# A two-block transformer kernel: norms handled tile by tile, norm evictions split between two engines, and one load of row constants moved

## The edit

The roots of the first block's norms are taken in two steps: one for all tiles but the last, one for the last. In layer 1's first norm the sums of squares of tiles 0 and 1 are taken inside the expert stage, and tiles 0 to 2 are scaled by VectorE ahead of the last tile's add. TensorE transposes all but the last tile into the ring's four banks first and adds the last tile's columns afterwards. The evictions with shift and scale go to VectorE for even columns and to ScalarE for odd ones. Each layer norm is done tile by tile: ScalarE takes one root per tile and scales nothing, and VectorE applies mean, root and row constants with two operations per tile. In the last three chunks of each feed-forward the down products of tile 1 are put off by one step. The loads of `lnrow` and `borow` are issued ahead of the load of the recurrent gates' weights (`wg`, which stands between the third and the fourth load of `lru_in`).

```diff
             for it in pl.items:
+                if it is pl.lru.wg:
+                    sp_e.wait_ge(x_new, XNEW["exp", 1])
+                    sp_e.dma_start(lnrow[:, :, :, :].rearrange("p i g d -> p (i g d)"),
+                                   w["lnrow"].partition_broadcast(P)).then_inc(rows_in, 16)
+                    sp_e.dma_start(borow, w["lru_b_out"].partition_broadcast(P)).then_inc(rows_in, 16)
                 for old in it.before.values():
                     release(old)
...
-                if it.kind == "lru_out" and it.i == 0:
-
-                    sp_e.wait_ge(x_new, XNEW["exp", 1])
-                    sp_e.dma_start(lnrow[:, :, :, :].rearrange("p i g d -> p (i g d)"),
-                                   w["lnrow"].partition_broadcast(P)).then_inc(rows_in, 16)
-                    sp_e.dma_start(borow, w["lru_b_out"].partition_broadcast(P)).then_inc(rows_in, 16)
...
             def norm_transposes(g0, base, n):
+                pe.wait_ge(xn_ready, base + n - 1)
+                for j in range(RING):
+                    claim(g0 + j)
+                    for t in range(n - 1):
+                        transpose(bank(g0 + j)[:, t * P:(t + 1) * P], xn[:, t, j * P:(j + 1) * P])
                 pe.wait_ge(xn_ready, base + n)
                 for j in range(DC):
-                    claim(g0 + j)
-                    for t in range(n):
+                    if j >= RING:
+                        claim(g0 + j)
+                    for t in range(n - 1 if j < RING else 0, n):
                         last = transpose(bank(g0 + j)[:, t * P:(t + 1) * P], xn[:, t, j * P:(j + 1) * P])
...
-                        for t in range(2):
-                            for h in range(2):
-                                last = mm(wbank(f.down + t)[:, h * 512:(h + 1) * 512],
...
+                        if i < FJ - 3:
+                            down(f, i, 0)
+                            down(f, i, 1)
+                        elif i == FJ - 3:
+                            down(f, i, 0)
+                        elif i == FJ - 2:
+                            down(f, i, 0)
+                            down(f, i - 1, 1)
+                        else:
+                            down(f, i, 0)
+                            down(f, i - 1, 1)
+                            down(f, i, 1)
...
+            def norm(g0, tiles, before, buf, l, which, ahead=0):
+
+                for a, b in ((ahead, tiles - 1), (tiles - 1, tiles)):
+                    need(squares(a, b, before, buf))
+                    a = 0 if b < tiles else a
+                    A(ss[:, 4 + a:4 + b], ss[:, a:b], ACT.Sqrt, scale=1.0 / D, bias=K("eps")).then_inc(std_ready, 1)
+                for j in range(1, DC, 2):
+                    g = g0 + j
+                    filled(act, g)
+                    for st in range(tiles // 2):
+                        ins = A(hT[:, j, st * SEQ:(st + 1) * SEQ], bank(g)[:, st * SEQ:(st + 1) * SEQ], ACT.Identity,
+                                scale=amod[:, l, which, j, st:st + 1],
+                                bias=mod[:, l, 3 * which * DC + j, st:st + 1])
+                    ins.then_inc(ring_free[g % RING], 1)
...
                     head_pairs(act, t, n, weights)
+                    if l == 0 and 1 <= t < n - 1:
+                        squares(t - 1, t, XNEW["exp", 0] - 4, None)
...
             def layer_norm(i):
-                act.wait_ge(stat_ready, STAT["ln", i])
-                A(lrs[:, :], lmv3[:, :, 1], ACT.Sqrt, bias=K("ln_eps")).then_inc(std_ready, 1)
-                act.wait_ge(lnb_ready, i + 1)
                 for t in range(2):
-                    A(x[:, t, :], x[:, t, :], ACT.Identity, scale=lrs[:, t:t + 1], bias=lnb[:, t:t + 1])\
-                        .then_inc(ln_scaled, 1)
+                    act.wait_ge(stat_ready, STAT["ln", i] + t + 1)
+                    A(lrs[:, t:t + 1], lmv3[:, t, 1:2], ACT.Sqrt, bias=K("ln_eps")).then_inc(std_ready, 1)
...
-                v = scales(l, 0)
-                need(v)
-                norm(s.norm1, 4, l, 0)
+                if l == 0:
+                    need(scales(l, 0))
+                    norm_rows(0, 3, l, 0)
+                norm_rows(3, 4, l, 0)
+                norm_columns(s.norm1, 4, l, 0)
...
                 for t in range(n):
                     add_to_x(s.out + t, t, xtmp[:, t % 2, :])
-                norm(s.norm2, n, l, 1)
+                norm_rows(0, n - 1, l, 1)
+                norm_rows(n - 1, n, l, 1)
+                norm_columns(s.norm2, n, l, 1)
...
+                if l == 0:
+                    norm_rows(0, n - 1, 1, 0)
                 add_to_x(s.exp + n - 1, n - 1, ytmp)
...
                     for h in range(2):
                         v = did(V.bn_stats(lst[:, 12 * t + 6 * h:12 * t + 6 * h + 6],
                                            x[:, t, h * 512:(h + 1) * 512]))
-                need(v)
-                for t in range(2):
-                    ins = V.bn_aggr(lmv3[:, t, :], lst[:, 12 * t:12 * t + 12])
-                ins.then_inc(stat_ready, 1)
-                dve.wait_ge(std_ready, STD["ln", i])
-                v = did(V.reciprocal(lrs, lrs))
-                need(v)
-
-                V.scalar_tensor_tensor(lnb, lmv3[:, :, 0], -1.0, lrs, ALU.mult, ALU.mult).then_inc(lnb_ready, 1)
-                for t in range(2):
-                    dve.wait_ge(ln_scaled, 2 * i + t + 1)
-                    need(did(V.tensor_tensor(x[:, t, :], x[:, t, :], lnrow[:, i, 0, :], ALU.mult)))
-                    V.tensor_tensor(x[:, t, :], x[:, t, :], lnrow[:, i, 1, :], ALU.add).then_inc(x_new, 1)
+                    need(v)
+                    V.bn_aggr(lmv3[:, t, :], lst[:, 12 * t:12 * t + 12]).then_inc(stat_ready, 1)
+                    dve.wait_ge(stat_ready, STAT["ln", i] + t + 1)
+                    v = did(V.scalar_tensor_tensor(x[:, t, :], x[:, t, :], lmv3[:, t, 0:1], lnrow[:, i, 0, :],
+                                                   ALU.subtract, ALU.mult))
+                    dve.wait_ge(std_ready, STD["ln", i] + t + 1)
+                    u = did(V.reciprocal(lrs[:, t:t + 1], lrs[:, t:t + 1]))
+                    need(u)
+                    V.scalar_tensor_tensor(x[:, t, :], x[:, t, :], lrs[:, t:t + 1], lnrow[:, i, 1, :],
+                                           ALU.mult, ALU.add).then_inc(x_new, 1)
```

More of the change, by code:

```diff
@@ L377, in build @@
         nmax, nms, rsum, rinv = tiny(4), tiny(4), tiny(4), tiny(4)
-        lst, lmv, lrs, lnb = tiny(24), tiny(4), tiny(2), tiny(2)
+        lst, lmv, lrs = tiny(24), tiny(4), tiny(2)
         sp = tiny(48)
@@ L500, in build @@
         xn_ready = sem("xn_ready")
-        lnb_ready = sem("lnb_ready")
-        ln_scaled = sem("ln_scaled")
         x_new = sem("x_new")
@@ L578, in build @@
             for k in ("norm1", "lat", "heads", "conv", "norm2"):
-                STD[k, l] = n_std.take() + 1
+                STD[k, l] = n_std.take(2 if k in ("norm1", "norm2") else 1) + 1
         for i in range(4):
-            STD["ln", i] = n_std.take() + 1
+            STD["ln", i] = n_std.take(2)
         XNEW, n_x = {}, Count()
@@ L598, in build @@
         for i in range(4):
-            STAT["ln", i] = n_stat.take() + 1
+            STAT["ln", i] = n_stat.take(2)
         GD = {}
@@ L1053, in _, with down @@
             rows(r.wo, r.out, xb)
+            def down(f, i, t):
+                for h in range(2):
+                    last = mm(wbank(f.down + t)[:, h * 512:(h + 1) * 512], fgT[:, i % 3, t * P:(t + 1) * P],
+                              W(f.items[i])[:, 2048 + h * 512:2048 + (h + 1) * 512],
+                              start=(i == 0), stop=(i == FJ - 1), skip_group_check=True)
+                if i == FJ - 1:
+                    last.then_inc(wide_full[(f.down + t) % WIDE], 1)
+                elif t == 1:
+                    last.then_inc(down_done, 1)
             def ffn(f, have):
@@ L1159, in _, with squares @@
             A(sp[:, 24:32], sp[:, 16:24], ACT.Ln).then_inc(sp_ready, 1)
-            def norm(tiles, before, buf):
+            def squares(a, b, before, buf):
                 last = 0
-                for t in range(tiles):
+                for t in range(a, b):
                     if before is not None:
@@ L1170, in norm @@
                                  accum_out=ss[:, t:t + 1]))
-                need(last)
-                A(ss[:, 4:4 + tiles], ss[:, 0:tiles], ACT.Sqrt, scale=1.0 / D, bias=K("eps")).then_inc(std_ready, 1)
+                return last
+            def norm(g0, tiles, before, buf, l, which, ahead=0):
[11 more added lines that the diff above has]
+                    ins.then_inc(ring_free[g % RING], 1)
             def gate_rows(gs):
@@ L1183, in _ @@
                 l, n, T = s.l, s.n, s.n * P
-                norm(4, XNEW["exp", 0] - 4 if l else None, None)
+                norm(s.norm1, 4, XNEW["exp", 0] - 4 if l else None, None, l, 0, ahead=2 if l else 0)
                 for i in (0, 2):
@@ L1275, in _ @@
```

(13 more changed lines are left out.)

## The program it belongs to

```python
# first block, per layer
hx = modulate(rmsnorm(x, lp['g_norm1']), sh, sc)            # and the same for ctx
...
x = x + gt[:, None, :] * branch_merge(a_x, zf_x, zc_x, zg_x, lp)
x = x + gt2[:, None, :] * peer_ffn(modulate(rmsnorm(x, g_norm2[i]), sh2, sc2), ...)

# second block
def layer_norm(x, g, b):
    xf = x.astype(jnp.float32)
    mu = jnp.mean(xf, axis=-1, keepdims=True)
    xc = xf - mu
    var = jnp.mean(xc * xc, axis=-1, keepdims=True)
    y = xc * lax.rsqrt(var + LN_EPS) * g.astype(jnp.float32) + b.astype(jnp.float32)
    return y.astype(x.dtype)

for layer in range(DEPTH):
    mix = rg_lru_block(...) if layer < N_A else stick_breaking_attention(...) @ attn_w_out[j]
    x = layer_norm(DN_ALPHA * x + mix, ln_g[layer, 0], ln_b[layer, 0])
    f = conv_ffn(x, ffn_w_up[layer], ffn_conv_w[layer], ffn_conv_b[layer], ffn_w_down[layer])
    x = layer_norm(DN_ALPHA * x + f, ln_g[layer, 1], ln_b[layer, 1])
```

## Where the time went without the edit

| what | before |
|---|---|
| median of 3 runs | 3731.99 us (3730.74 to 3737.33) |
| the profiled execution | 3729.12 us, span 3727.3 us |
| PE busy | 3066.5 us (82%) |
| DVE busy | 2116.5 us (57%) |
| ACT busy | 989.1 us (27%) |
| POOL busy | 1064.5 us (29%) |
| mean DMA rate | 278 GB/s |
| chain that ended last: PE ring L1064 | 9% of the span |
| chain: PE wide L909 | 3% |
| chain: PE ring L1018 | 3% |
| chain: DMA wbuf<-in_lru_out | 1% |

### One profiled run, no edit

One profiled execution on the slowest core, in us unless ns is written; L12 is line 12 of the kernel. 1 busy time (PEld: TensorE's weight loads), 2 busy tenths in 40 slices (PEclk: granted clock), 3 DMA queues, 4 the chain that ended last, 5 costly groups with the idle time before them and its releaser, 6 DMA issues. The chain is left out here.

```text
span 3727.3 us, 34545 instructions
## 1 busy us (share of the span) xinstructions
PE 3066.5 (82%) x9132; PEld 1638.4 (44%) x9132; DVE 2116.5 (57%) x4976; ACT 989.1 (27%) x2897; POOL 1064.5 (29%) x820
## 2 busy tenths in 40 slices
PE   7789988777777777777778997777777889987998
PEld 5454444232332332232245863223222657764676
DVE  5888824677677767677647126766665422213323
ACT  1240012333333333333323113333332310023101
POOL 0000001555555555555510004555555000000000
PEclk9999999999999999999989999999999999997999
DMA  6125624999999999999941329999999324441343
GB/s 252 68 91 214 234 78 165 421 422 422 421 422 422 422 421 422 422 418 422 422 188 46 115 118 406 422 422 421 422 422 422 139 107 153 151 158 40 136 153 113
DMA packets 133022, 1037.41 MB, mean 278 GB/s; under 512 B 14768, under 2 KB 14896, under 8 KB 16304
## 3 DMA queue, kind: packets, MB, share of 16 engines
q0 software_dynamic: 110592, 805.36, 52.0%
q1 hardware_dynamic: 22320, 230.70, 16.4%
HBM read 1034.95 MB, written 1.05 MB: 278 GB/s over the span
## 5 line engine op out<-in xcount | busy, mean ns | idle before, releaser
L981 PE MATMUL wide<-arena 128*128 128x512 f32 x2304 | 1074.2, 610 | 347.0 <-ACT arena L1331 347.0
L1502 POOL DMA_INDIRECT arena<-in_uv_tab,arena x576 | 782.6, 1359 | 640.5 <-PE wide L981 545.6
L1983 DVE CUSTOM_DVE_ANT_0 arena<-arena,xn 128x1024 f32<-128x1024 f32 x576 | 704.2, 1224 | 383.8 <-DMA arena<-in_uv_tab,arena 370.9
L981 PEld LDWEIGHTS wide<-arena 128*128 128x128 f32 x2304 | 418.3, 191 | 974.3 <-ACT arena L1331 553.3
L981 PE MATMUL wide<-hT_b,arena 128*128 128x512 f32 x768 | 360.7, 613 | 122.3 <-ACT arena L1331 122.3
L1322 ACT ACTIVATE arena<-arena 128x2 f32<-128x2 f32 x384 | 78.7, 205 | 1225.9 <-DVE arena L1983 1225.9
L1064 PE MATMUL ring<-hT_b,wbuf 128*128 128x256 f32 x1536 | 338.8, 379 | 2.7 <-ACT hT_b L1343 2.7
L1502 POOL DMA_INDIRECT hT_b<-in_uv_tab,arena x192 | 258.8, 1348 | 232.4 <-PE wide L981 184.2
L1983 DVE CUSTOM_DVE_ANT_0 hT_b<-hT_b,xn 128x1024 f32<-128x1024 f32 x192 | 235.0, 1224 | 148.8 <-DMA hT_b<-in_uv_tab,arena 148.8
L1064 PEld LDWEIGHTS ring<-hT_b,wbuf 128*128 128x128 f32 x1536 | 291.7, 190 | 60.7 <-issue 23.3
L1492 POOL COPY arena<-arena 128x16 uint32 (+1 forms) x48 | 23.0, 480 | 945.9 <-DVE arena L1944 945.6
(11 more groups left out here) (268 smaller groups left out, 3007.5 us busy)
## 6 DMA issues: line engine op xcount, KB each, us to landing
wbuf<-in_w_ffn SPq DMA_DIRECT2D x48, 1536.0 KB, 6.3
wbuf<-in_w_mod_rows SPq DMA_DIRECT2D x44, 1024.0 KB, 5.1
wbuf<-in_w_m SPq DMA_DIRECT2D x16, 2048.0 KB, 8.3
arena<-in_uv_tab,arena POOLq DMA_INDIRECT x576, 12.5
wbuf<-in_w_out SPq DMA_DIRECT2D x4, 2048.0 KB, 7.6
wbuf<-in_w_query SPq DMA_DIRECT2D x4, 2048.0 KB, 7.5
wbuf<-in_lru_in SPq DMA_DIRECT2D x4, 2048.0 KB, 12.2
wbuf<-in_w_a SPq DMA_DIRECT2D x4, 1344.0 KB, 11.9
```

The costliest lines, as they stand in the source:

```text
L981: last = mm(wbank(g)[:, h * 512:(h + 1) * 512], dg[:, k % SLOTS, :], uv[k % SLOTS][:, D + h * 512:D + (h + 1) * 512], start=False, stop=False,
L1502: nc.gpsimd.indirect_dma_start(uv[k % SLOTS], None, w["uv_tab"], bass.IndirectOffsetOnAxis(ap=ixf[:, par, k:k + 1], axis=0))\
L1983: V.tensor_tensor_reduce(u, u, xn[:, t, :], 1.0, 0.0, ALU.mult, ALU.add, dots[:, par, k:k + 1]).then_inc(dot_done, 1)
```

## Timing with the edit

Faster: a run takes 0.67% less time than it did.

The changed kernel takes 3707.76 us (median of 4 runs, 3706.7 to 3709.0) against 3732.26 us (3730.74 to 3737.33): a ratio of 0.9933, 95% interval 0.9921 to 0.9946. That is 24.5 us less, where 34.5 us were forecast; the time lies inside the stated range of 3689 to 3710 us, near its upper end.

The account below looks back on a forecast made before the run. Where the change acts, only the norm's own chain was taken to bound the kernel, with TensorE idle. Recurrence 5 us, layer norms 14.5 us and first-block norms 15 us sum to 34.5 of 3732: 3697.5 us, range 3689 to 3710.

Parts of the forecast that it names:

- the recurrence: Wait for the output weights: with row constants loaded some 50 us earlier, VectorE sets TensorE's start, 5 us less.
- the two layer norms behind a plain matmul: Tile 0 done under tile 1's matmuls, tile 1 costs two operations: about 10 us left of 14.2, 4.2 us less each.
- the two layer norms behind a feed-forward: Tile 0's result comes only a few matmuls ahead and VectorE is busy with both tiles: 3 us less each.
- The forecast's own terms for the four layer norms: Layer norms between sublayers: 4.2 us less twice and 3 us less twice, stated as 14.5 us in all.
- layer 1's second norm: First block, norm with two tiles: little time to scale early tiles, 3 us less.
- layer 1's first norm: First block: table load, three of four scalings and nearly half of the evictions leave the chain, 6.5 us less.
- layer 0's second: First block, second norm with four tiles: little time to scale early tiles, 4.5 us less.
- The squares inside the expert stage: Squares now taken inside the expert stage may cost a microsecond.
- little of it should be absorbed: Whole kernel: little of the 34.5 us saved should be lost, as the stages follow each other through x.
- Layer 0's first norm: Start of the first block: it waits for VectorE's modulation products, so only 1 us less.
- The forecast's way to a slower end: Split transposes and ScalarE's evictions wait on each other, squares delay ScalarE in experts: over 35 us lost, about 3745 us; slower 0.01.

## Afterwards

### Why the prediction was right in its sign and about 10 us too hopeful

**The main cause of the 24.5 us.** Between two sublayers TensorE stands idle until x is normed, and the change took the norm's work out of that gap: added up over the traces of before and after, the stretches that hold a norm, and the recurrence's wait for a load, are 34.1 us shorter. The largest are 7.9 us in the recurrence (some 4 to 6 us of them by the loads, as below), 6.0 us in layer 1's first norm (17.40 to 11.41 us from the last tile's add to the next matmul), 4.6 us in layer 0's second norm (17.05 to 12.48 us), and 4.3 us each in the two layer norms that follow a plain matmul (14.24 to 9.96 us and 12.98 to 8.71 us). With the layer norms changed alone the kernel took 3723.48 us against 3733.67 us (ratio 0.9974, 0.9964 to 0.9985), and with the loads of the row constants moved alone 3726.26 us (ratio 0.9977, 0.9968 to 0.9987). These two parts make 17.6 us of the gain by the medians. The norms of the first block, as a group, were not run alone: their share rests on their gaps in the traces, and which of their parts (early scalings, split transposes, shared evictions) gave how much was not measured. In the same pair of traces layer 0's mixer, the attention and the two feed-forwards are 14.6 us longer together, since the profiled execution of the kernel before happened to be fast there; on averages over all executions it is some 5 us.

**Right: the recurrence, forecast 5 us.** The output weights no longer queue behind 4.5 MB, and VectorE ends the wait. With the loads moved alone the time from the issue of the output weights to TensorE's start fell from 23.0 to 19.0 us. The stretch (from the end of layer 1's experts to the first layer norm) fell by 7.9 us between the two traces, 5.9 us with the loads moved alone. The rest beyond the 4 us goes with TensorE's clock in this stretch: the length in kernels with the old place of the loads runs from 107.56 to 111.19 us, and the shortest is the one execution in which the clock was not halved for 6.8 us near 2907 us. That part is luck of the execution as far as is known, and no merit of the forecast.

**Right: the two layer norms behind a plain matmul, forecast 4.2 us each.** 4.28 and 4.27 us in the whole change, the same with the layer norms changed alone.

**Wrong in size: the two layer norms behind a feed-forward, forecast 3 us each, measured 1.3 us each.** The forecast's reason for less than 4.2 us was sound, that tile 0's result comes only a few matmuls ahead and VectorE is busy with both tiles, but it took 3 us without a sum. In the traces VectorE works through both tiles in 12.22 us before and 10.91 us after: it has as many full-width operations per tile as before, and only its waits for ScalarE (1.67 us) left. The new order of the down products, meant to bring tile 0's result earlier, did not: with the old order put back both gaps were the same to 0.04 us (14.15 and 14.11 us, 10.93 and 10.93 us), and the time was 3705.86 us. The products that were put off had filled TensorE's wait for the next chunk's input; without them it waits 1.66 us, and tile 0's result comes 8.99 us after the group's start as against 9.00 us. This step made 3.4 us of the miss. (The forecast's own terms for the four layer norms add up to 14.4 us, not 14.5.)

**Wrong in size: layer 1's second norm, forecast 3 us.** The gap itself shortened by 2.85 us (11.67 to 8.82 us), but norm and expert stage together by only 1.0 us on average of four executions each (703.2 to 702.2 us). The granted clock is halved for 6.8 us in both kernels: before, from 2204.1 us, over a wait and over transposes behind which VectorE's eight evictions ran without a gap, and after, from 2198.5 us, over the transposes back to rows. Timeline of before and of the changed kernel:

```profile
2211.44 1.73 PEld L699 LDWEIGHTS ring<-const,hT_b 128*128 128x128 f32 x16 [1.39 <-issue]
2211.47 1.94 PE L699 MATMUL ring<-const,hT_b 128*128 128x128 f32 x16 [1.01 <-DVE hT_b L1614]
```

```profile
2202.02 3.54 PE L696 MATMUL ring<-const,hT_b 128*128 128x128 f32 x16 [0.85 <-ACT hT_b L1198]
```

The same 16 instructions take 1.6 us more (3.54 us, before 1.94 us).

**Nearly right: layer 1's first norm and layer 0's second, forecast 6.5 and 4.5 us.** 6.0 and 4.6 us. The squares inside the expert stage, for which a microsecond was set aside, cost nothing that can be seen: layer 0's second norm and its experts together shortened by 5.1 us on average.

**Wrong: "little of it should be absorbed".** The step that failed is that time saved in a gap reaches the end. Layer 0's first norm gives 1.6 us at its end (1.4 us on average) and loses them. TensorE comes to the mixer early, VectorE does not, since it waits for loads of modulation rows that follow each other through one slot (14.6 to 16.6 us of waits, 11.7 to 13.6 us with the old norm); from 131 us on TensorE then waits 3.1 to 3.5 us for VectorE in three of four executions, where with the old norm it waits 2.4 to 2.6 us in three of four. In all four executions with the new norm its granted clock averages 0.83 from 120 to 130 us, where it is 1.00 in all four with the old norm; what this lower clock costs was not separated. With that norm's old form put back alone the kernel took 3705.57 us (3707.76 with it), and with it alone changed 3735.7 us against 3731.91 (ratio 1.0006, 0.9996 to 1.0017). On average the mixer ended 2.6 us later with the new norm, but with ranges that overlap (549.4 to 555.0 us against 547.6 to 551.9 us). So this part bought nothing; that it costs 2 to 3 us is likely and not shown. (The forecast's way to a slower end did not come; for its 3745 us some 47 us would have had to be lost, and not just over 35 us.)

**A cost that the forecast had left out: TensorE's clock behind a shorter gap.** With useless matmuls put into three of the gaps the kernel took 3701.5 us instead of 3707.76 us, and behind two of them the granted clock stayed at 1.00 (2.4 GHz) where it had been 0.50 (1.2 GHz) after idle stretches of 4.3 and 4.7 us. Right behind these two gaps that gave 2.3 and 1.4 us. The cost is there, then, but most of it was there in the kernel before too: the attention took 161.3 to 164.6 us with the old gaps and 163.3 to 163.7 us with the new. Only in feed-forward 0 does the change itself pay, 1.4 us on average (248.3 us in three executions with the old layer norms, 249.7 us in five with the new): before, the matmuls begin at 3028.51 us, when the clock is back; in the changed kernel they begin 9.96 us after tile 1's add, in the middle of the slow stretch. The Trainium skill, "TensorE: Matmul & The Clock Gate", section "What's actually happening", says that the number of matmuls which one and the same kernel runs at the lower clock at its start differs between runs (6, 11 or 14). The traces here show such differences in the middle of a kernel, with 246.93, 248.91 and 248.94 us for the first feed-forward in three executions of the same code.

**The sum.** On averages the miss is made of about 4 us in layer 0's mixer (493.4 us on average with the old norm and 497.4 us with the new), 3.4 us in the layer norms behind the feed-forwards, 2 us in layer 1's second norm and 1.4 us in feed-forward 0, less some 2 us by which the recurrence and layer 0's first two norms did better than forecast: 34.5 us less about 8.8 us is 25.7 us, and 24.5 us were measured.

### What to carry to other kernels

Where one engine idles through a chain of small operations between two dense stages, the work on all tiles but the last can leave the chain, and the gain can be summed from durations: here to within half a microsecond in five of eight gaps. The two gaps missed by 1.7 us each are those in which one engine works through both tiles in a row: there only that engine's waits can leave, so count its operations before and after. What stands behind the gap has to be read too: work that is put off must not be the work that covered another wait, and an engine that arrives early at a point where a second engine sets the pace gains nothing. A stretch of dense matmuls varies by 2 to 4 us between executions through the granted clock, so a difference of that size is read from several traces, never from one of each kernel.

### What the runs showed of the hardware

- The granted clock fell to 0.50 in stretches of 3.4 to 20.5 us, and where these lie against the work differs between executions of the same code.
- In the changed kernel's first three layer norms TensorE stood idle for 6.0, 4.3 and 4.7 us, then ran 8 transposes, and the matmuls behind them started at 0.50: 9 instructions of 128x256 in 4 us instead of 19. Dense matmuls in the gap held the clock at 1.00 in two of three places, with 7 and 5 added 128x512 matmuls and 1.8 us without work ahead of the first real matmul; with 6 added ones in the first place they did not.
- A 4 MB broadcast load of the row constants landed in 12.0 us, and two loads of 2 MB issued right behind it in a median of 20.1 us; without it ahead of them they took 10.4 us.
- VectorE's operation with a scalar per row and a full second operand, `(x - mean) * gain` on 128x1024, took 1.28 us; the plain product or sum of two such tiles takes 1.22 to 1.23 us. Joining two steps into one costs about 0.06 us.
- ScalarE's square needed no table load behind the root: in layer 1's first norm of the changed kernel the first root runs at 1913.09 us, the last tile's square at 1918.20 us and its root at 1919.38 us, with no load between. The load took 1.28 us. The Trainium skill, "ScalarE: Activation LUTs", section "What ACT_TABLE_LOAD costs", has 1283 ns for it; the trace agrees on the load. The same section adds a drain of 1380 ns to every switch, which is not seen here: the square before the load ends at 1911.78 us in layer 1's first norm, the load runs from 1911.80 us, and the root starts at 1913.09 us.
